# Seven half-size products for each of the first mixer's values and gate, and second expert matrices loaded and multiplied in pairs

## The edit

The values and the gate of the first mixer are each formed by seven products of four matmuls over shared input sums and weight sums (formed in place in the weight slots; three value sums lie in slots 0 and 1). VectorE and ScalarE add the products. The output projection's weights are therefore loaded into slots 0 and 1 later. Scores of levels 6 and 7 are copied by ScalarE in whole blocks. In all quads but a layer's first and last, two experts' second matrices share one 128-partition home (64 partitions each), are loaded by one 4 MB transfer, and are multiplied in eight steps of 64 rows instead of four of 128. The order of the first loads and the places of some tiles change.

The core of the diff:

```diff
+PLACES = (4, 5, 1, 2, 3, 0, 6, 7)
+PAIR_HOMES = (PLACES[3], PLACES[6])
+HP = P // 2
...
-                return ((f_done, 2), (f_done, 4), (q_done, 7), (q_done, 7), (vg_done, 3), (vg_done, 4), (vg_done, 6),
-                        (vg_done, 8), (pr_done, 6), (pr_done, 7))[c]
+                return ((vg_done, 13), (vg_done, 14), (q_done, 7), (q_done, 7), (vg_done, 7), (vg_done, 7), (vg_done, 12),
+                        (vg_done, 12), (pr_done, 6), (pr_done, 7))[c]
...
-            for j in range(2):
-                load(MIX0 + 8 + j, rows_view(chunk(MIX0 + 8 + j)), row_half(hg_w_out[0], j))
...
+                down_pairs = moe_w_out[layer].rearrange("(g e) (p k) n -> g (e p) (k n)", e=2, k=2 * KF)
+                def load_down_pair(g, y):
+                    sp.dma_start(pair_home[y], down_pairs[g]).then_inc(down_in[2 * y], 16)
...
                     if layer == 0:
+                        for j in range(2):
+                            load(MIX0 + 8 + j, rows_view(chunk(MIX0 + 8 + j)), row_half(hg_w_out[0], j))
                         sp.wait_ge(pred_done, LEVELS + 1)
                         load_down(SPARE, SPARE)
...
-                        for x in range(GRP):
-                            load_down(e0 + x, x)
+                        for y in range(GRP // 2):
+                            load_down_pair(it * (GRP * UN // 2) + u * (GRP // 2) + y, y)
...
+            def hold_first(dst, n, bank):
+                act.wait_ge(vg_done, n)
+                for a in (1, 0):
+                    act.copy(cell(dst, a, 0), ps[:, bank, :]).then_inc(copied, 1)
+            def tanh_of(i, a, half, n):
+                act.wait_ge(gate_ready, n)
+                act.activation(gate_tanh[i], cell(gate, a, half), ACT.Tanh, scale=0.5).then_inc(g_exp, 1)
+            hold_first(gate, 2, 7)
+            tanh_of(0, 0, 0, 1)
...
-            for l, (kind, i) in enumerate(VG):
-                if l < LEVELS:
-                    pack_sources(l + 1)
-                half = slice((i // 2) * 512, (i // 2 + 1) * 512)
-                act.wait_ge(vg_done, l + 1)
-                if kind:
-                    act.activation(gate[:, i % 2, half], ps[:, 4 + l % 4, :], ACT.Tanh, scale=0.5).then_inc(g_exp, 1)
-                else:
-                    if i == 0:
-                        act.wait_ge(bias_moved, 16)
-                    act.copy(v_all[:, i % 2, half], ps[:, 4 + l % 4, :]).then_inc(v_ready, 1)
+            def scored_blocks(l):
+                m = 1 << l >> 1
+                act.wait_ge(lev_done, l + 1)
+                act.wait_ge(pred_done, l)
+                for a in range(TT):
+                    for n in range(P // (2 * m)):
+                        rows = slice((2 * n + a) * m, (2 * n + a + 1) * m)
+                        cols = slice((2 * n + 1 - a) * m, (2 * n + 2 - a) * m)
+                        scored = level_banks(l)[rows].rearrange("p b (h a t) -> p (b h) a t", h=4, a=TT)
+                        i = act.copy(sdiag[rows].rearrange("p (h a) t -> p h a t", a=TT)[:, :, a, cols],
+                                     scored[:, :, a, n * m:(n + 1) * m])
+                i.then_inc(pred_done, 1)
+            pack_sources(1)
+            pack_sources(2)
+            tanh_of(1, 0, 1, 4)
+            pack_sources(3)
+            tanh_of(2, 1, 1, 5)
+            act.wait_ge(bias_moved, 16)
+            hold_first(v_all, 8, 5)
+            pack_sources(4)
+            tanh_of(3, 1, 0, 7)
+            pack_sources(5)
+            pack_sources(6)
+            scored_blocks(6)
+            pack_sources(7)
+            scored_blocks(7)
...
+            def weight_sum(dst, left, right):
+                dve.tensor_tensor(dst, left, right, ALU.subtract).then_inc(sums_ready, 1)
+            def sum_T1(c):
+                loaded_in(c)
+                loaded_in(c + 1)
+                weight_sum(mix_quarter(c, 0, 1), mix_quarter(c, 0, 1), mix_quarter(c, 0, 0))
+            def sum_T2(c, n):
+                dve.wait_ge(sums_ready, n)
+                weight_sum(mix_quarter(c, 0, 1), mix_quarter(c, 1, 1), mix_quarter(c, 0, 1))
+            def sum_T34(c, j, n):
+                dve.wait_ge(sums_ready, n)
+                weight_sum(mix_quarter(c, j, 0), mix_quarter(c, 0, 1), mix_quarter(c, j, 0))
+            def combined(v, a, half, src, bank, product_n, ready_n, op=ALU.add):
+                dve.wait_ge(vg_done, product_n)
+                if ready_n:
+                    dve.wait_ge(gate_ready, ready_n)
+                dve.tensor_tensor(cell(v, a, half), cell(v, *src), ps[:, bank, :], op).then_inc(gate_ready, 1)
+            def gate_silu(i, a, half):
+                dve.wait_ge(g_exp, i + 1)
+                dve.scalar_tensor_tensor(cell(gate, a, half), gate_tanh[i], 1.0, cell(gate, a, half), ALU.add, ALU.mult)\
+                   .then_inc(gate_ready, 1)
...
+                if l >= LEVELS - 1:
+                    dve.wait_ge(upd_ready, l + 1)
+                    return
...
-            for l in range(LEVELS + 1):
-                level(l)
-                if l and VG[l - 1][0]:
-                    silu_gate(VG[l - 1][1])
-            dve.wait_ge(gate_ready, 4)
+            level(0)
+            combined(gate, 1, 0, (1, 0), 5, 4, 0)
+            combined(gate, 1, 1, (1, 0), 6, 1, 2)
+            level(1)
+            combined(gate, 0, 1, (1, 1), 7, 5, 3)
+            level(2)
+            combined(gate, 1, 1, (1, 1), 4, 6, 3)
+            combined(gate, 1, 0, (1, 0), 4, 6, 3)
+            level(3)
+            combined(gate, 1, 0, (1, 0), 6, 7, 6, ALU.subtract)
+            weight_sum(v_T4, v_T2, mix_quarter(MIX_V, 1, 0))
+            level(4)
+            gate_silu(0, 0, 0)
+            gate_silu(1, 0, 1)
+            dve.wait_ge(copied, 7)
+            combined(v_all, 1, 0, (1, 0), 4, 10, 0)
+            combined(v_all, 1, 1, (1, 0), 7, 9, 10)
+            level(5)
+            combined(v_all, 0, 1, (1, 1), 6, 11, 11)
+            combined(v_all, 0, 0, (0, 0), 5, 12, 0)
+            level(6)
+            combined(v_all, 1, 1, (1, 1), 7, 13, 11)
+            combined(v_all, 1, 0, (1, 0), 7, 13, 11)
+            level(7)
+            gate_silu(2, 1, 1)
+            combined(v_all, 1, 0, (1, 0), 6, 14, 15, ALU.subtract)
+            gate_silu(3, 1, 0)
+            dve.wait_ge(gate_ready, 18)
             column_difference(MIX0 + 8, OUT_SUMS[0], out_quarter)
...
-            def project(c, lhs, bank, a, signal):
-
-                arrived(c)
-                for k in range(KD):
-                    i = mm(ps[:, bank, :], lhs[:, k, a * P:(a + 1) * P], up_view(c)[:, k, :], k == 0, k == KD - 1)
-                i.then_inc(signal, 1)
...
+            pe.wait_ge(f_exp, 4)
+            pe.wait_ge(sums_ready, 10)
+            column_product(5, S[:, 1], BG[0][1])
+            pe.wait_ge(copied, 5)
+            arrived(MIX_G + 1)
+            column_product(7, S[:, 3], BG[1][1], first_ks)
+            level(1)
+            column_product(7, S[:, 3], BG[1][1], last_ks)
+            pe.wait_ge(gate_ready, 1)
+            pe.wait_ge(sums_ready, 12)
+            column_product(4, S[:, 2], BG[0][0])
+            level(2)
+            pe.wait_ge(gate_ready, 3)
+            pe.wait_ge(sums_ready, 14)
+            column_product(6, A[1][1], BG[1][0])
+            arrived(MIX_V)
+            column_product(5, A[0][0], BV[0][0], first_ks)
+            level(3)
+            column_product(5, A[0][0], BV[0][0], last_ks)
+            pe.wait_ge(gate_ready, 4)
+            column_product(7, S[:, 0], BV[0][1])
+            level(4)
+            pe.wait_ge(gate_ready, 6)
+            column_product(4, S[:, 1], v_T2)
+            pe.wait_ge(gate_ready, 7)
+            arrived(MIX_V + 1)
+            column_product(6, S[:, 3], BV[1][1], first_ks)
+            level(5)
+            column_product(6, S[:, 3], BV[1][1], last_ks)
+            pe.wait_ge(copied, 7)
+            column_product(5, A[0][1], BV[1][0])
+            level(6)
+            pe.wait_ge(gate_ready, 11)
+            column_product(7, S[:, 2], v_T3)
+            level(7)
+            pe.wait_ge(gate_ready, 12)
+            pe.wait_ge(sums_ready, 15)
+            column_product(6, A[1][1], v_T4)
             pe.wait_ge(upd_ready, LEVELS + 1)
             pe.wait_ge(pred_done, LEVELS)
             for h in range(H):
                 i = mm(ps[:, h // 4, (h % 4) * P:(h % 4 + 1) * P], k3[:, h, 0:P], q3[:, h, P:T])
             i.then_inc(lev_done, 1)
             pe.wait_ge(pred_done, LEVELS + 1)
-            pe.wait_ge(gate_ready, 4)
             for a in range(TT):
-                pe.wait_ge(v_ready, 3 + a)
+                pe.wait_ge(gate_ready, 17 if a else 13)
...
+            def hidden_T_paired(bank, signal):
+                for k in range(2 * KF):
+                    for e in range(2):
+                        i = mm(ps[HP * e:HP * e + HP, bank, k * HP:(k + 1) * HP], hid[:, k * HP:(k + 1) * HP],
```

(164 more changed lines are left out.)

2 lines of the change are left out of this document (1 added, 1 removed).

## The program it belongs to

```python
def hgrn2_mixer(h, w_in, lower_bound, o_norm, w_out):      # layer 0
    q, f_logit, i, g = split(h @ w_in, 4)                   # 256x1024 @ 1024x4096
    f = lb + (1 - lb) * sigmoid(f_logit); k = 1 - f
    o = gated_linear_attention(q * HG_DK ** -0.5, k, v=i, decay=f)
    return (rms_norm(o, o_norm) * silu(g)) @ w_out

def expert_block(xb, e):                                    # both layers, 32 experts
    hu = xb @ w_in[e]                                       # 1024 -> 2*512
    return (silu(hu[:, :512]) * hu[:, 512:]) @ w_out[e]     # 512 -> 1024
```

## The kernel as it stood

| what | value |
|---|---|
| median of 3 runs | 1159.47 us (1158.52 to 1159.68) |
| profiled execution, own time | 1156.08 us |
| its span in the profile | 1154.2 us |
| PE / DVE / ACT busy, share of span | 72% / 23% / 13% |
| HBM over the span | 444.28 MB read, 387 GB/s |
| chain that ended last | PE 49%, DMA 45% |

### Its profile

How to read it: one execution, slowest core, us unless ns; L and a number is a source line. 1 busy time by engine, 2 the same in 40 slices (tenths; PEclk the granted TensorE clock), 3 DMA queues, 4 the chain that set the end, 5 groups by cost and what they waited for, 6 DMA issues and landing times.

```text
span 1154.2 us, 12221 instructions
## 1 busy us (share of the span) xinstructions
PE 827.1 (72%) x5182; PEld 398.1 (34%) x5182; DVE 269.7 (23%) x497; ACT 147.0 (13%) x336; POOL 24.0 (2%) x27
## 2 busy tenths in 40 slices
PE   9999999673727282819789999968281919190968
PEld 8965655230303030303134565523030303030312
DVE  3565573010101010101038746301010101010101
ACT  2011212010101010101021251201010101010101
POOL 1000110000000000000002100000000000000000
PEclk9999999895959595959899999989595959595989
DMA  9994398999999999999999828899999999999997
GB/s 348 283 337 203 145 411 367 428 429 428 432 426 436 422 434 428 430 426 426 425 417 403 366 92 364 355 428 433 426 432 427 433 426 435 424 432 428 426 424 278
DMA packets 44105, 447.63 MB, mean 388 GB/s; under 512 B 3440, under 2 KB 5784, under 8 KB 23832
## 3 DMA queue, kind: packets, MB, share of 16 engines
q1 hardware_dynamic: 41984, 444.29, 91.9%
q10 hardware_dynamic: 2072, 2.62, 1.2%
HBM read 444.28 MB, written 2.62 MB: 387 GB/s over the span
## 4 chain that ended last, share of the span: by engine, by line
PE 49%; DMA 45%; SPq 4%; issue 1%; DVE 1%; ACT 1%; POOL 0%; POOLq 0%; DVEq 0%
PE ps L1412 47%; DMA ring<-in_moe_w_in 43%; SPq L473 3%; DMA spare<-in_moe_w_out 2%; SPq L385 1%; PE ps L1415 1%; ACT ps L678 0%; DVE work L1245 0%; ACT work L674 0%; DVE work L1240 0%; ACT work L645 0%; ACT work L781 0%; DVE work L839 0%; DVE ring L1293 0%; ACT work L769 0%
## 5 line engine op out<-in xcount | busy, mean ns | idle before, releaser
L1412 PE MATMUL ps<-ring,work 128*32 128x512 f32 (+1 forms) x2464 | 442.1, 655 | 289.8 <-DMA ring<-in_moe_w_in 278.2
L1412 PEld LDWEIGHTS ps<-ring,work 128*32 128x32 f32 (+1 forms) x2464 | 149.7, 133 | 560.4 <-issue 559.0
L1412 PE MATMUL ps<-work 128*32 128x512 f32 (+3 forms) x1170 | 209.7, 524 | 12.2 <-DVE work L1245 9.8
L1237 DVE SCALAR_TENSOR_TENSOR work<-work,ps 128x512 f32<-128x512 f32 x16 | 17.4, 1085 | 634.7 <-ACT work L704 634.7
L1412 PEld LDWEIGHTS ps<-work 128*32 128x32 f32 (+2 forms) x1170 | 87.7, 137 | 122.4 <-issue 108.5
L1412 PE MATMUL ps<-spare,work 128*32 128x512 f32 x256 | 113.8, 594 | 0.0
L704 ACT ACTIVATE work<-ps 128x512 f32<-128x512 f32 x16 | 17.5, 1095 | 538.6 <-PE ps L1412 538.6
L1412 PEld LDWEIGHTS ps<-work,xs 128*128 128x128 f32 x512 | 58.8, 192 | 15.1 <-issue 15.1
L1412 PE MATMUL ps<-work,xs 128*128 128x128 f32 x512 | 62.8, 279 | 0.0
L1412 PE MATMUL ps<-work,ring 128*128 128x128 f32 (+1 forms) x352 | 53.3, 313 | 0.3 <-DVE work L839 0.3
L1412 PEld LDWEIGHTS ps<-work,ring 128*128 128x128 f32 x352 | 49.3, 191 | 4.5 <-issue 0.6
(11 more groups left out here) (163 smaller groups left out, 367.2 us busy)
## 6 DMA issues: line engine op xcount, KB each, us to landing
ring<-in_moe_w_in SPq DMA_DIRECT2D x38, 4096.0 KB, 30.5
ring<-in_moe_w_in SPq DMA_DIRECT2D x50, 2048.0 KB, 15.1
work<-in_moe_w_out SPq DMA_DIRECT2D x42, 2048.0 KB, 34.6
spare<-in_moe_w_out SPq DMA_DIRECT2D x14, 2048.0 KB, 46.1
ring<-in_hg_w_in SPq DMA_DIRECT2D x7, 2048.0 KB, 21.5
work<-in_moe_w_out SPq DMA_DIRECT2D x6, 1024.0 KB, 32.8
ring<-in_w_kv SPq DMA_DIRECT2D x3, 2048.0 KB, 27.9
work<-in_moe_w_out SPq DMA_DIRECT2D x9, 512.0 KB, 29.0
```

What stands on the lines that cost most here:

```text
L1237: dve.scalar_tensor_tensor(hid_rows, hid_rows, 1.0, in_hidden(6), ALU.add, ALU.mult).then_inc(silu_ready, 1)
L1412: return pe.matmul(o, l, r, start=start, stop=stop)
```

## A guess before measuring

It took TensorE as the bound until the first expert sums, then weight transfers with a full DMA queue. Mixer 3 us net and expert rows 4 us: 1159.5 - 3 - 4 = 1152.5 us, range 1147.5 to 1158.0.

## Timing with the edit

Change in run time: +1.4%.

| | before | changed |
|---|---|---|
| median | 1158.6 us (6 runs, 1156.87 to 1159.68) | 1173.73 us (6 runs, 1170.81 to 1175.05) |
| ratio to before, 95% interval | 1 | 1.0137 (1.0123 to 1.0150) |
| span of the profiled execution | 1154.2 us | 1172.7 us |
| PE / DVE busy, share of span | 72% / 23% | 78% / 25% |
| HBM over the span | 387 GB/s | 381 GB/s |

A forecast was written before the change was run, and what follows sets the result against it.

The forecast's parts named there:

- VectorE still keeps pace with TensorE: First mixer: VectorE, with eight weight sums and fourteen additions of about 0.69 us, less two score copies, keeps pace, little room.
- The projection comes about 4 us late: Mixer's output projection: weights land 5 us after the last product, VectorE's 2.29 us difference precedes the squares; about 4 us late.
- TensorE saves about 7.0 us: First mixer's values and gate: 56 matmuls instead of 64, so TensorE saves 8, about 7.0 us.
- 4 us gained in the experts, if row length is the reason that the queue moved 434 and not 426 GB/s: Expert stages: twelve of sixteen quads load second matrices in 32 KB rows, 232.0 instead of 236.3 us.
- The second products, at twice the TensorE time, cost nothing: Expert stages: about 7 us more TensorE time a quad falls into idle time (6.73 us busy of 28).
- The named way to a slower kernel: VectorE 1 us behind in each of seven levels, late output weights 4 more, longer rows nothing: 1163 us; slower 0.08.

## Review

### Why the prediction was wrong: VectorE waited for weights

**Main cause.** The change makes VectorE form weight sums of the gate and of the values early, between the query additions. Their weights land late: VectorE stood idle 24.9 us for them, until 53.1 and 72.95 us, and TensorE in turn 11.7 us, with two query products at a lower clock behind these waits (5.26 and 5.44 instead of 3.73 us, 3.2 us more together). They land late because a copy of bias rows to HBM, issued among these loads, runs beside them. Issued only after the value weights, with all else as in the changed kernel, the copy lets them land before 53 us, and the kernel takes 1160.4 us, a ratio to the kernel before of 0.9995 instead of 1.0137: about 16 us, as much as the whole loss.

Up to the first expert sums the terms add up: TensorE saved 6.3 us, the late weights cost 15.9 and the late output weights 7.2, which makes 16.8 us, and the block began 17.3 us late.

The copy alone fills 45.8% of the 16 engines (48 GB/s). By the Trainium skill, "DMA: Bandwidth & Descriptors", section "Why a DMA increments its semaphore by 16 and not by 1", a transfer is split over the largest number of engines up to 16 that divides the outermost dimension of both sides. The outermost dimension is 8 heads here, so it would be 8 engines, and the traces agree with their 45.8%, which is just under the half that 8 of 16 can fill. The same page's section "Queues, rings and completion order" says that an engine takes turns between its queues by packets. Hence the weights' share on these engines would come last; in the changed kernel's windows from 40 to 70 us the queues together moved 203 to 211 GB/s against 385 GB/s from 40 to 50 us with the copy late. Which engine carried which packet isn't read here, so that the copy delays the loads is shown by moving it, and that it does so on eight shared engines is inferred.

**"VectorE still keeps pace with TensorE": this step failed.** It added up VectorE's work and put nothing for the time at which the weights land; in the run it stood idle 24.9 us for them. The trace of the kernel before already held that time. There the last load of the value weights (start us, us of issuing; below it, from the DMA view of 40 to 75 us, count, size and us to landing) reads:

```profile
33.22 12.64 SPq L349 DMA_DIRECT2D ring<-in_hg_w_in  x1
...
ring<-in_hg_w_in SPq DMA_DIRECT2D x1, 2048.0 KB, 39.5
```

So it landed at about 72.7 us before too, against 72.8 in the changed kernel: the change didn't delay the weights, it made VectorE read them, in its program order ahead of sums that TensorE waits for. As a sum of work the step was nearly right: with the bias copy late and the output weights' difference behind the squares, TensorE's waits for other engines between 45 and 130 us come to 0.4 us. But VectorE is 92 to 100% busy from 80 to 110 us, so idle time while waiting for weights can't be made good there. With the value sums put behind the query additions, and the copy early, the stop of 4.0 us before a query product turned into one of 5.7 us before the first level, ratio 1.0133 (1.0076 to 1.0190): a gain from order isn't shown, one from earlier landing is.

**"The projection comes about 4 us late", as the output weights land 5 us after the last product and VectorE takes their difference ahead of the head norm's squares: right in kind, undersized.** The first half landed 6.5 us after the last product (149.5 against 143.04 us). The squares began 8.9 us after it instead of 3.4, so 5.5 us late, and behind TensorE's stop of 5.0 us the first projection product took 5.54 instead of 3.67 us, at a lower clock. With VectorE's difference of these weights put behind the squares, and nothing else moved, the ratio fell from 1.0137 to 1.0077, by 7 us.

**"TensorE saves about 7.0 us", from eight matmuls fewer: right.** With both delays removed (the copy late, the difference behind the squares) the projection started 6.3 us earlier than in the kernel before, and the kernel took 1150.8 us, ratio 0.9926 (0.9898 to 0.9955).

**"4 us gained in the experts, if row length is the reason that the queue moved 434 and not 426 GB/s": no such gain shows.** With rows of 32 KB the queue moved 422 to 433 GB/s in four windows while second matrices arrived, 428 in the mean; with rows of 16 KB it was 426 to 431, and 428 in the mean too. Four quads took 235.0 against 235.3 us. Putting the single loads back gave 1.0150 (1.0120 to 1.0180) against 1.0137; this interval alone leaves room for 4 us, but over the whole stretch from the experts on, profiled kernels with pairs took 981.6 us in the mean of five and those without 981.1 in the mean of three. The two windows that the prediction compared held second and first matrices, and TensorE was busy for all of 12 us in the one and 6.73 of 28 us in the other. In the changed kernel both kinds come in rows of 32 KB, and the queue still moved 428 GB/s for second and 434 to 436 for first matrices, so row length doesn't make the difference; what does wasn't tried.

**"The second products, at twice the TensorE time, cost nothing": right** as far as these numbers tell. TensorE's busy share rose from 72% to 78% of the span, and the stretch from the experts on took as long: the added time fell where TensorE waits for the next first matrices.

**The named way to a slower kernel** reached 1163 us by VectorE falling behind by 1 us at each of seven levels, with late output weights and no gain from rows. The last two came true, the first didn't: 15.9 us were lost ahead of the levels, and in them TensorE waited for 0.4 us.

### What to carry to other kernels

When a change makes an engine read weights earlier than anything did before, look up when each of them lands in the profile before (issue plus time to landing, here 33.2 + 39.5 us); that nothing waited for a load says nothing of its landing time. In an engine that will be full afterwards, a wait ahead of the full stretch can't be made up in it, and moving the waiting work later in program order may only move the stop. A small copy can hold back large loads far beyond its bytes, as this one of 1536 KB did: issue it when no one waits for what it runs beside.

### What was not expected of the hardware

A copy of 1536 KB, 1024 rows of 1536 bytes out of eight partitions, took 41 us from its issue, and moved 48 GB/s in a stretch in which nothing ran beside it. Beside this copy, the last of the value weights landed at 72.8 us instead of before 53 us.

After TensorE stood for 7.8, 4.0 and 5.0 us, the granted clock was below 1 in the window of 10 us at its end or just behind it (0.77, 0.86, 0.72), and the product behind it took 5.3 to 5.5 us instead of 3.7; each stop thus cost at least 1.5 to 1.9 us more than its length.
